# Delta-rule input projections from split halves: three 256-column products in place of one, VectorE making the remainders, buffers laid out anew

### What is the reference?

```python
def gated_deltanet(u, w_in, conv_w, a_log, dt_bias, norm_gain, w_out):
    proj = u @ w_in                                    # (256,1024) @ (1024, 6176)
    qkv = jax.nn.silu(causal_dwconv(proj[..., :GDN_QKV_DIM], conv_w))
    z = proj[..., GDN_QKV_DIM:GDN_QKV_DIM + GDN_VAL_DIM]
    ...                                                # q, k, v, b, a cut out; beta, g from b, a
    o = chunk_gated_delta_rule(q, k, v, g, beta)       # 16 heads, chunks of 64
    o = rms_norm(o, norm_gain) * jax.nn.silu(z)
    return o.reshape(B, S, GDN_VAL_DIM) @ w_out
```

### What was edited?

The 49 units of the delta-rule input (one of gates, 48 of projections) now go through the same splitting as the feed-forward units, with three slots of the split buffers in place of four. Each product becomes three matmuls of 256 columns in fp32r. The norm ahead of the stage writes `u_halves` in place of `u`. ScalarE makes the hi half of unit j+3 and VectorE the lo half when unit j has been taken. The gate unit and the first input unit are multiplied together, chunk by chunk, as the input arrives. The split buffers take up the SBUF space that `gdn_tiles` had, so the stage's buffers move to the free fourth slots, to `u`, `scaled`, the second half of `mix` and to the arena; `qk_rt` shares its place with `qk_sq`. SyncE reloads a ring slot when its unit has been split, not when it has been multiplied.

```diff
-SPLIT = 4
+SPLIT, GDN_SPLIT = 4, 3
...
+        SPLIT_RUNS = [(("ffn0",), SPLIT), (("gdn_gates", "gdn_in"), GDN_SPLIT), (("ffn1", "ffn2"), SPLIT), (("ffn3", "ffn4"), SPLIT),
+                      (("ffn5",), SPLIT)]
...
         def gdn_unit_pe(pe, i, j):
...
-            s = take_unit(pe, FIRST_UNIT["gdn_in"], x)
+            s = split_wait(pe, "gdn_in", x)
             for k in range(C):
-                last = nc.tensor.matmul(ps[:, x % 2, 0:T], ring[:, s, k], u[:, k], start=(k == 0), stop=(k == C - 1))
+                last = split_product_whole(ps[:, x % 2, 0:T], w_hi[:, s, k], w_lo[:, s, k], u_halves[:, k], k == 0, k == C - 1)
             last.then_inc(unit_done, 1)
...
         def gdn_pe(pe):
-            first = FIRST_UNIT["gdn_gates"]
-            s = take_unit(pe, first, 0)
+            gates_slot, first_slot = split_wait(pe, "gdn_gates", 0), split_wait(pe, "gdn_in", 0)
             for k in range(C):
-                pe.wait_ge(u_ready, u_count(2, k))
-                last = nc.tensor.matmul(ps[:, 4, 0:T], ring[:, s, k], u[:, k], start=(k == 0), stop=(k == C - 1))
-            last.then_inc(unit_done, 1)
-            for j in range(3):
+                pe.wait_ge(u_lo_ready, 8 * HALVES_OF[2] + k + 1)
+                for bank, s in ((4, gates_slot), (0, first_slot)):
+                    last = split_product_whole(ps[:, bank, 0:T], w_hi[:, s, k], w_lo[:, s, k], u_halves[:, k], k == 0, k == C - 1)
+                    if k == C - 1:
+                        last.then_inc(unit_done, 1)
+            for j in range(1, 4):
                 gdn_unit_pe(pe, 0, j)
...
+        def gdn_hi_act(act, i, j):
+            if 12 * i + j + GDN_SPLIT < 12 * N_TURNS:
+                split_hi(act, "gdn_in", 12 * i + j + GDN_SPLIT)
+        def gdn_lo_dve(dve, i, j):
+            if 12 * i + j + GDN_SPLIT < 12 * N_TURNS:
+                split_lo(dve, "gdn_in", 12 * i + j + GDN_SPLIT)
...
                     level_act(act, i, lv, 0)
                     level_act(act, i, lv, 1)
+                    for j in tiles:
+                        gdn_hi_act(act, i + 1, j)
...
                         for j in fill_tiles(i, lv - 1):
                             taps_conv_dve(dve, steps, i + 1, j)
+                            gdn_lo_dve(dve, i + 1, j)
...
                     unit_lower_dve(dve, i + 1, 0)
+                    gdn_lo_dve(dve, i + 1, 8)
                     unit_lower_dve(dve, i + 1, 1)
+                    gdn_lo_dve(dve, i + 1, 9)
                     masked_products_dve(dve, steps, i + 1)
+                    gdn_lo_dve(dve, i + 1, 10)
                 out_gate_dve(dve, i)
+                if more:
+                    gdn_lo_dve(dve, i + 1, 11)
```

More of the change, by code:

```diff
@@ L300, in norm_gate_dve, with norm_dve @@
             steps.mark(nc.vector.tensor_scalar(half_gate[:], mods[:, ga:ga + 8], 1.0 if s == 1 else 0.5, None, ALU.mult))
-        def norm_dve(dve, k, q=None):
+        def norm_dve(dve, k):
+            halves = k in HALVES_OF
             dve.wait_ge(root_ready, k + 1)
@@ L305, in norm_dve @@
                 dve.wait_ge(hg_ready, 8 * k + c + 1)
-                if q is None and k not in MODS:
+                if not halves and k not in MODS:
                     nc.vector.tensor_tensor(u[:, c], scaled[:, c], rstd[:], ALU.mult).then_inc(out_ready if k == 10 else u_ready, 1)
@@ L309, in norm_dve, with norm_low_dve @@
                     nc.vector.tensor_tensor(scaled[:, c], scaled[:, c], rstd[:], ALU.mult).then_inc(scaled_ready, 1)
[L310 to L317, removed]
+                if halves and c:
+                    norm_low_dve(dve, k, c - 1)
+            if halves:
+                norm_low_dve(dve, k, C - 1)
+        def norm_low_dve(dve, k, c):
+            dve.wait_ge(u_hi_ready, 8 * HALVES_OF[k] + c + 1)
             hi = u_halves[:, c, 0].bitcast(F32)
@@ L325, in norm_low_dve @@
             ins.then_inc(u_lo_ready, 1)
-        U_BASE = {0: 0, 2: 8, 5: 16, 8: 24}
-        SCALED_BASE = {1: 0, 3: 8, 4: 16, 5: 24, 6: 32, 7: 40, 8: 48, 9: 56}
+        U_BASE = {0: 0, 5: 8, 8: 16}
+        SCALED_BASE = {1: 0, 2: 8, 3: 16, 4: 24, 5: 32, 6: 40, 7: 48, 8: 56, 9: 64}
+        HALVES_OF = {1: 0, 2: 1, 3: 2, 4: 3, 6: 4, 7: 5, 9: 6}
         def u_count(k, c):
@@ L379, in build @@
         assert ADA_BASE[6] == MOD_TILES
+        SPLIT_RUNS = [(("ffn0",), SPLIT), (("gdn_gates", "gdn_in"), GDN_SPLIT), (("ffn1", "ffn2"), SPLIT), (("ffn3", "ffn4"), SPLIT),
+                      (("ffn5",), SPLIT)]
+        SPLIT_M, SPLIT_UNIT, SPLIT_SLOT, SPLIT_PREV = {}, [], [], []
+        used = {}
+        for names, slots in SPLIT_RUNS:
+            units = [FIRST_UNIT[name] + j for name in names for j in range(dict(UNITS)[name])]
+            for at, n in enumerate(units):
+                SPLIT_M[n] = len(SPLIT_UNIT)
+                SPLIT_UNIT.append(n)
+                SPLIT_SLOT.append(at % slots)
+                SPLIT_PREV.append(used.get(at % slots))
+                used[at % slots] = n
         def split_at(q, j):
[L383 to L388, removed]
+            return SPLIT_M[FIRST_UNIT[q if isinstance(q, str) else f"ffn{q}"]] + j
         def split_hi(act, q, j):
             m = split_at(q, j)
-            n = split_unit(m)
+            n, s = SPLIT_UNIT[m], SPLIT_SLOT[m]
             act.wait_ge(raw_ready[n % RING], 16 * (n // RING + 1))
-            if m >= SPLIT:
-                act.wait_ge(unit_done, split_unit(m - SPLIT) + 1)
-            nc.scalar.activation(w_hi[:, m % SPLIT], ring[:, n % RING], ACT.Copy).then_inc(hi_ready, 1)
+            if SPLIT_PREV[m] is not None:
+                act.wait_ge(unit_done, SPLIT_PREV[m] + 1)
+            nc.scalar.activation(w_hi[:, s], ring[:, n % RING], ACT.Copy).then_inc(hi_ready, 1)
         def split_lo(dve, q, j):
             m = split_at(q, j)
-            n = split_unit(m)
+            n, s = SPLIT_UNIT[m], SPLIT_SLOT[m]
             dve.wait_ge(hi_ready, m + 1)
-            nc.vector.tensor_tensor(w_lo[:, m % SPLIT], ring[:, n % RING], w_hi[:, m % SPLIT].bitcast(F32), ALU.subtract).then_inc(lo_ready, 1)
+            nc.vector.tensor_tensor(w_lo[:, s], ring[:, n % RING], w_hi[:, s].bitcast(F32), ALU.subtract).then_inc(lo_ready, 1)
         def split_wait(pe, q, j):
@@ L406, in split_wait @@
             pe.wait_ge(lo_ready, m + 1)
-            return m % SPLIT
+            return SPLIT_SLOT[m]
         def norm_split_act(act, k, q):
@@ L940, in build @@
         qk1_ready = sem("moba_qk_ready")
+        g_beta = sem("beta_ready")
         g_gates, g_rows_out, g_rows, g_cols, g_colsx = (sem(n) for n in (
@@ L961, in build @@
         HALVES = (slice(0, H), slice(H, P))
[L962 to L967, removed]
+        flat_tile = lambda x: x.rearrange("p c t -> p (c t)")
+        gd = Carver(arena, AR)
+        spare_hi = Carver(gdn_tiles[:, GDN_SPLIT * D:SPLIT * D], (SPLIT - GDN_SPLIT) * D)
+        spare_lo = Carver(gdn_tiles[:, (SPLIT + GDN_SPLIT) * D:2 * SPLIT * D], (SPLIT - GDN_SPLIT) * D)
+        in_u, in_scaled = Carver(flat_tile(u[:]), C * T), Carver(flat_tile(scaled[:]), C * T)
+        in_mix = Carver(flat_tile(mix[:, C:2 * C]), C * T)
+        g_row, b_row = in_scaled.cut(GB, T), in_scaled.cut(GB, T)
+        m_tab, cbuf = in_u.cut(2, GB, P), in_u.cut(4, T)
+        qkv = in_mix.cut(8, T)
+        qk_sq, qkn = spare_hi.cut(4, T), spare_lo.cut(2, 2, T)
+        qk_rt = qk_sq
+        egr, ber = gd.cut(GB, P), gd.cut(GB, P)
+        x_, ip, xb = gd.cut(2, GB, H), gd.cut(2, GB, H), gd.cut(2, GB, H)
         qk_tab = gd.cut(2, GB, P)
@@ L1036, in gate_cols_pe @@
             pe.wait_ge(g_gates, 1)
+            pe.wait_ge(g_beta, 1)
             for t in range(2):
@@ L1193, in gdn_pe @@
         def gdn_pe(pe):
-            first = FIRST_UNIT["gdn_gates"]
-            s = take_unit(pe, first, 0)
+            gates_slot, first_slot = split_wait(pe, "gdn_gates", 0), split_wait(pe, "gdn_in", 0)
             for k in range(C):
-                pe.wait_ge(u_ready, u_count(2, k))
-                last = nc.tensor.matmul(ps[:, 4, 0:T], ring[:, s, k], u[:, k], start=(k == 0), stop=(k == C - 1))
-            last.then_inc(unit_done, 1)
-            for j in range(3):
+                pe.wait_ge(u_lo_ready, 8 * HALVES_OF[2] + k + 1)
[4 more added lines that the diff above has]
+            for j in range(1, 4):
                 gdn_unit_pe(pe, 0, j)
             gate_cols_pe(pe)
-            for j in range(3, 6):
+            for j in range(4, 6):
                 gdn_unit_pe(pe, 0, j)
@@ L1378, in gdn_act @@
         def gdn_act(act, steps):
+            tap_act(act, 0, 0)
+            split_hi(act, "gdn_in", 2)
             gdn_gates_act(act, steps)
-            for j in range(6):
+            tap_act(act, 0, 1)
+            gdn_hi_act(act, 0, 0)
+            gdn_beta_act(act)
+            silu_conv_act(act, 0, 0)
+            gdn_hi_act(act, 0, 1)
+            for j in range(2, 6):
                 tap_act(act, 0, j)
-                if j:
```

(70 more changed lines are left out.)

25 lines of the change are left out of this document (13 added, 12 removed).

### What does the profiler show before the change?

How to read it: one execution, slowest core, us unless ns; L and a number is a source line. 1 busy time by engine, 2 the same in 40 slices (tenths; PEclk the granted TensorE clock), 3 DMA queues, 4 the chain that set the end, 5 groups by cost and what they waited for, 6 DMA issues and landing times.

```text
span 1989.5 us, 29651 instructions
## 1 busy us (share of the span) xinstructions
PE 1877.3 (94%) x11868; PEld 1623.7 (82%) x11868; DVE 1268.2 (64%) x2120; ACT 952.0 (48%) x1618; POOL 83.1 (4%) x161
## 2 busy tenths in 40 slices
PE   8689999989999999999999999899999999889998
PEld 6578888878888887888888888788888888778887
DVE  5627888445345218887788849398879884227664
ACT  3336664345445326664555421465555552146553
POOL 0000001000000000001000100010100010000000
PEclk9789999999999999999999999999999999889999
DMA  5116558433232236558688934488868884325552
GB/s 192 50 58 218 191 187 288 150 117 107 86 107 86 76 117 222 191 180 290 216 293 284 338 122 138 166 300 285 312 221 308 284 308 159 117 93 193 191 189 87
DMA packets 102374, 373.85 MB, mean 188 GB/s; under 512 B 11392, under 2 KB 11552, under 8 KB 101984
## 3 DMA queue, kind: packets, MB, share of 16 engines
q1 hardware_dynamic: 79920, 289.88, 42.3%
q0 software_dynamic: 22320, 82.09, 12.2%
HBM read 370.85 MB, written 1.08 MB: 187 GB/s over the span
## 4 chain that ended last, share of the span: by engine, by line
PE 88%; DVE 7%; ACT 3%; issue 1%; DMA 0%; DVEq 0%; SPq 0%; ACTq 0%
PE ps L419 35%; PE ps L420 17%; PE ps L1007 8%; PE ps L1022 3%; PE ps L360 3%; PE ps L1648 3%; PE ps L1829 2%; PE ps L285 2%; PE ps L1674 1%; PE ps L738 1%; PE ps L1118 1%; DVE weights_lo L402 1%; PE ps L1129 1%; DVE ffn_tiles L592 1%; PE ps L426 1%
## 5 line engine op out<-in xcount | busy, mean ns | idle before, releaser
L419 PE MATMUL ps<-u_halves,weights_hi 128*128 128x512 f32 x2176 | 770.1, 399 | 15.1 <-DVE u_halves L322 10.4
L420 PE MATMUL ps<-u_halves,weights_lo 128*128 128x256 f32 x2176 | 611.4, 281 | 0.0
L402 DVE TENSOR_TENSOR weights_lo<-weight_ring,weights_hi 128x1024 fp32r<-128x1024 f32 x408 | 499.2, 1224 | 142.1 <-ACT weights_hi L396 141.8
L396 ACT ACTIVATE weights_hi<-weight_ring 128x1024 fp32r<-128x1024 f32 x408 | 430.1, 1056 | 257.2 <-PE ps L420 244.5
L419 PEld LDWEIGHTS ps<-u_halves,weights_hi 128*128 128x128 f32 x2176 | 413.0, 190 | 115.7 <-DVE u_halves L322 12.0
L420 PEld LDWEIGHTS ps<-u_halves,weights_lo 128*128 128x128 f32 x2176 | 414.8, 191 | 0.0
L419 PE MATMUL ps<-act_halves,weights_hi 128*128 128x512 f32 x952 | 343.8, 405 | 0.0
L420 PE MATMUL ps<-act_halves,weights_lo 128*128 128x256 f32 x952 | 266.9, 280 | 0.0
L419 PEld LDWEIGHTS ps<-act_halves,weights_hi 128*128 128x128 f32 x952 | 179.5, 189 | 42.7
L420 PEld LDWEIGHTS ps<-act_halves,weights_lo 128*128 128x128 f32 x952 | 180.2, 189 | 0.9
L1007 PE MATMUL ps<-u,weight_ring 128*128 128x256 f32 x768 | 174.9, 384 | 1.6 <-DVE gdn_tiles L1462 1.6
(11 more groups left out here) (255 smaller groups left out, 2092.6 us busy)
## 6 DMA issues: line engine op xcount, KB each, us to landing
weight_ring<-in_w SPq DMA_DIRECT2D x545, 512.0 KB, 3.6
ffn_tiles<-in_ada POOLq DMA_DIRECT2D x144, 512.0 KB, 5.0
gdn_tiles<-gates_scratch POOLq DMA_DIRECT2D x8, 512.0 KB, 5.2
arena<-in_alibi POOLq DMA_DIRECT2D x1, 1536.0 KB, 6.6
h<-in_x SPq DMA_DIRECT2D x4, 256.0 KB, 3.6
out<-u SPq DMA_DIRECT2D x1, 1024.0 KB, 3.9
consts<-in_consts SPq DMA_DIRECT2D x1, 704.0 KB, 9.4
cond<-in_cond SPq DMA_DIRECT2D x1, 512.0 KB, 10.1
```

What stands on the lines that cost most here:

```text
L396: nc.scalar.activation(w_hi[:, m % SPLIT], ring[:, n % RING], ACT.Copy).then_inc(hi_ready, 1)
L402: nc.vector.tensor_tensor(w_lo[:, m % SPLIT], ring[:, n % RING], w_hi[:, m % SPLIT].bitcast(F32), ALU.subtract).then_inc(lo_ready, 1)
L419: nc.tensor.matmul(ps[:, bank], hi, halves, start=start, stop=False, skip_group_check=True)
L420: return nc.tensor.matmul(ps[:, bank, 0:T], lo, halves[:, 0], start=False, stop=stop, skip_group_check=True)
```

### What were the times without the change?

| | |
|---|---|
| median of 3 runs | 1992.79 us (1990.05 to 1995.48) |
| the profiled execution's own time | 1991.33 us |
| its span in the profile | 1989.5 us |
| TensorE busy | 1877.3 us (94%) |
| VectorE busy | 1268.2 us (64%) |
| ScalarE busy | 952.0 us (48%) |
| mean granted TensorE clock | 0.973 |
| chain that ended last, by engine | PE 88%, DVE 7%, ACT 3%, issue 1% |
| the same chain, the input projections' line L1007 | 8% |

### What happened to the run time?

Change in run time: +1.7%.

The changed kernel took 2028.63 us (median of 4, 2024.18 to 2031.51) beside 1994.13 us (1990.05 to 1998.36) for the kernel before. The ratio is 1.0172, with a 95% interval of 1.0144 to 1.0200: it became slower by about 34 us. The profiled execution has a span of 2022.4 us, against 1989.5 us before.

The account below looks back on a forecast made before the run. TensorE was taken to bound the stage. About 38 us less work on 49 units, reduced by new waits, left 15 to 18 us from the turns and 4 us from turn 0, about 21 us: 1972 us, range 1959 to 1983.

Parts of the forecast that it names:

- TensorE bounds the stage: After turn 0's units, TensorE is busy 89.58 of 90 us and 79.58 of 80 us; VectorE and ScalarE about 40 to 45%.
- The gain of a unit: In the 49 delta-rule units, a unit of eight products takes 0.77 us less TensorE time, about 38 us in all.
- The three fp32r matmuls at 0.36 us a product: In the delta-rule units, three fp32r matmuls at 0.12 us each replace a float32 product of 0.455 us.
- The load of the halves: 49 hi halves of 1.056 us on ScalarE (52 us) and 49 lo halves of 1.224 us on VectorE (60 us).
- both engines have room: By load, ScalarE and VectorE have room for the halves, each going to about 70% of a turn.
- 3 to 4 us of new TensorE waits: In each of the three later turns, 3 to 4 us of new waits out of 9 us saved.
- the unit that is split just before it is needed: Unit 3 in each later turn, one of two places expected to hold the 3 to 4 us of new TensorE waits.
- the second half's masks: Second place in each later turn expected to hold the 3 to 4 us of new TensorE waits.
- the full clock: After turn 0's units, TensorE is taken to run at the full granted clock.
- Turn 0 was to bring 4 us: In turn 0, little of its 9 us comes in, as a conv tile costs VectorE about a unit's time; 4 us taken.
- The rival, every lo half in series with TensorE: Lo halves' 60 us would outweigh the 38 us, ending near 2015 us; slower by over 0.3% had chance 0.04.

### Why was the prediction wrong?

The prediction was 1972 us, with a range of 1959 to 1983; the changed kernel took 2028.63 us. The main cause: VectorE runs in order, and lo halves, each waiting for a hi half that ScalarE made late, were put ahead of work that TensorE's chain needed. With the whole computation kept and only VectorE's order changed, so that the convolutions, the decay table and the last level's mask come before the lo halves, the kernel took 1984.14 us where the changed kernel took 2028.63 us. Moving only the halves that stand before the last level's mask, in each of three loops, brought 1999.54 us. The Trainium skill's page "TensorE: Matmul & The Clock Gate", section "Architectural detail: the array is 16× 32×32, not 1× 128×128", says that the ScalarE and VectorE queues are strictly first in, first out; the trace agrees, with VectorE idle for 4.15 us before a lo half, until 489.17 us, though ScalarE had finished its part of the decay table that stands behind it at 478.96 us.

The points, one by one:

- That TensorE bounds the stage was right. It was idle for 0.36 us in a loop of 74.87 us before the change.
- The gain of a unit was mis-sized. The prediction took 0.455 us for a float32 product from the busy time of all such products, which counts the tail of the last record at each unit's end (a row of 27 records lasts 5.99 us: they follow each other by 0.216 us, and the last one lasts 0.38 us), and came to 0.77 us a unit and 38 us. Two levels that differ by one unit show 3.46 us for a unit before and 2.88 us after, so 0.58 us a unit and 28 us in all. A loop at the full clock bears it out: with VectorE's order changed, TensorE was busy for 67.56 us of the first loop, and 74.51 less twelve units at 0.58 is 67.55. The three fp32r matmuls at 0.36 us a product were right.
- The load of the halves was right (1.056 us on ScalarE, 1.222 us on VectorE), and so was that both engines have room: they are busy for 53 and 55% of the three loops, below the 70% expected.
- The step that failed is "3 to 4 us of new TensorE waits" in each later turn. The three loops, in each of which one turn's levels overlap the next turn's units, hold 12.7, 11.0 and 11.0 us of idle time, where the kernel before had 0.36. The prediction did say that the halves run in order between the chain's steps; it mis-sized what that costs. It looked for the waits around the unit that is split just before it is needed, and around the second half's masks. In the three loops the table of waits has none for a lo half: 21.2 us are for the last level's masks, 9.8 us for those of the other levels and 3.2 us for convolutions; the only 0.8 us for lo halves stand in turn 0. The prediction did not look at what stands behind a lo half on VectorE while it waits for ScalarE. Before the last level, that is one convolution, the 3.1 us decay table and the mask: 4.15 us of waiting and two halves of 1.22 us turned the 6.85 us from mask to mask into 13.28 us, and TensorE waited 7.1 us. A run in which both halves were cut to 16 of 1024 columns, with all their waits kept, still had 3.31 us of waiting there and took 1989.99 us: TensorE still waited 4.1 us there in place of 7.1. So the place costs time even with halves that take almost none, and the halves' own time, in that place, costs the rest.
- The prediction took the full clock for granted and gave no time to its fall. In eight stretches of the changed kernel's stage, 61.5 us in all, the clock was 0.50, and 38.0 us of TensorE work ran in them, half of which, 19 us, would not have been needed at the full clock. Not all of it is new: up to turn 0's level 0 the kernel before had about 7 us at 0.50 as well (0.95 granted over 66.98 us). In the three loops it had none, and there the changed kernel ran 25.3 us of work in five such stretches, so 12.7 us are lost. With the last levels' three waits filled with matmuls whose results are thrown away, the clock stayed at 1.00 through the three loops, they became 11.2 us shorter, and the kernel took 2013.78 us in place of 2028.63.
- Turn 0 was to bring 4 us. Up to its level 0 it took 73.50 us and not 66.98, so it lost 6.5 us. The same fault stands there: the lo half of unit 11 waits 2.73 us on VectorE ahead of the decay arguments, and TensorE waits 8.2 us at the end of that chain, for the matrices from which the inverse starts. Of these, 4.6 us were there before the change. A further wait of 3.4 us is new; it lies behind another lo half, which waits 3.42 us for ScalarE. The lines of the kernel before (L1081) and of the changed one (L1096):

```profile
PE ps L1081 <- DVE gdn_tiles L1522: 4.6, 1, 4.6
```
```profile
PE ps L1096 <- DVE arena L1566: 8.2, 1, 8.2
PE ps L1096 <- DVE arena L1575: 3.4, 1, 3.4
```

With the lo halves moved in turn 0 too, the wait of 3.4 us is gone, the other is 6.1 us, and the stretch takes 66.52 us.
- The rival, every lo half in series with TensorE, was priced at 2015 us. It was the right kind of mechanism with the wrong terms. Only some halves hold up TensorE, but a wait behind one has ScalarE's lateness in it, and it can have a stretch at half clock behind it, which the rival did not count.

The sum for the three loops, from the rows: full-clock work of 67.5 us a loop (74.51 less twelve units at 0.58) is 21 us less than before for three; idle time is 34.7 us in place of 1.1, so 34 us more; the busy time beyond 67.5 us a loop is 12 us, which agrees with the 12.7 us from the five stretches at half clock. Together 25 us, and the loops are 24.7 us longer. The prediction had put these three terms at 28 us, 9 to 12 us and nothing. With turn 0's 6.5 us that is 31.3 us of the 32.9 us between the two profiled spans. The buffers' new places are no part of it: with them and the joint start of the gate unit kept, but one float32 matmul a product and no split, the kernel took 1995.24 us beside 1993.27.

What stays open: the order that moves all the lo halves still gives loops of 71.7 us, 4 us above the 67.5 us of full-clock work. They hold 4.3, 2.6 and 2.6 us of idle time, and in the second and third 1.5 us of work more, at a granted clock of 0.98. Moving ScalarE's hi halves ahead of the root before the last level was not tried.

### What carries over to other kernels?

Spare time on an engine is not enough to place work on it. Follow its own order: whatever waits there holds up all that stands behind it, so an operation that waits for a late result belongs behind those that the bounding engine waits for. Take the cost of one operation from two stretches that differ by it, not from a group's busy time divided by its count. And where the bounding engine is TensorE, look behind a wait of several microseconds for work at the half clock: here each wait of 7.1 us was followed by 4.8 to 6.4 us of such work, half of which was lost.

### What did the hardware show that was not expected?

- The clock's share was larger than was worked out from the rows. When the last level's wait in each of the three loops was filled with matmuls, the work at half clock behind these waits, 5.2, 4.8 and 6.4 us, was to give 8 us back; the three loops became 11.2 us shorter. The difference is in the levels before: the 6.8 us stretch at 0.50 from 634.8 to 641.6 us, with 6.05 us of work in it, and the 3.4 us one from 552.9 us are gone as well. TensorE's waits there are the same 2.5 us as in the changed kernel, so the length of the wait alone did not decide whether the clock dropped.
- TensorE idle for 2.5 us before a level did not lower the clock in the first loop, while the same wait in the second and third loops of the changed kernel was followed by 3.4 and 6.8 us at 0.50. The reason for the difference was not looked into.
